# Value products of an attention kernel in 32-column tiles, four side by side

## The chip, the cores and the metric

The kernel runs on all 8 cores of one Trainium2 chip, each core on one sequence of the batch. The metric is the device time in microseconds of the slowest core.

## What is computed

One encoder layer with two attention mixers side by side, for x of 8 x 2048 x 1024. Each mixer has 8 heads of 64 in 2 key-value groups.

```
h = x @ w_in ; qa, ka, va, za, qb, kb, vb, zb, ga, gb = split(h)
ya = softmax over |t-s| <= 128 (qa ka^T / 8 - slope |t-s|, with a sink) @ va      # mixer A
qh, kh = rope(rms_norm(qb)), rope(rms_norm(kb))
yb = softmax over all keys (qh kh^T / 8) @ vb                                     # mixer B
ya = (ya * silu(za)) @ w_proj_a ; yb = (yb * silu(zb)) @ w_proj_b
y  = (sigmoid(ga + b) * ya + sigmoid(gb + b') * yb) @ w_out
out = layer_norm(2**0.25 * x + y) * ln_g + ln_b
```

## The kernel before

The program records every operation with the keys that it reads and writes, in one order, and `Sched.emit` puts it on its engine's queue in that order, with waits on semaphores where an operation needs one of another engine. TensorE's own operations don't wait for each other.

Up to some 88 us the first part makes keys, values and mixer B's queries for all 16 tiles of 128 tokens. VX[:, j, :] holds the values of key block j, 64 columns for each of two key-value groups of either mixer. Then come the attention passes, 16 of mixer B and 16 of mixer A: a pass is (kind, c, Q), with c a pair of heads (one of each key-value group) and Q a block of 512 queries. A pass of B has 16 steps, one for each key block, and a pass of A has 3, each with one or two parts (j, a, b): key block j against the query columns a to b. A batch is two steps of B or one of A. After 586 us there is no attention left.

For a batch the loop over `all_b` does this, and so orders TensorE's queue: scores of the batch after the next (`scores`: two products with 64 rows each, one per head, stationary KB or KA, into a pair of the PSUM banks 0 to 3), the value products of this batch (`pv`, into bank XBK = 4), then, after every fourth step of B and at the end of a pass of A, the denominators' products of the steps since the last (`ones`, into bank YBK = 5), and then a share of dense products from a list (`pump`: projections with 128 x 128 weights, 512 columns each, banks 6 and 7). ScalarE turns the scores of both heads into PT with one exponential (`exp`, 128 x 1024), and VectorE multiplies by the bias in mixer A (`bias`).

`pv` (line 792) makes for each part and each head h one product: stationary the 64 value columns of that head's group, moving PT[:, slot, h, a:b], output the 64 partitions of head h in bank 4. Two such products take two column tiles of TensorE's array. `ones` (line 804) makes for each step four products, one for each head and half f of the 512 queries: stationary ONES (128 x 32), moving 256 columns of PT, output 32 partitions in bank 5. Bank 4 is accumulated over a pass; at its end `epilogue` has VectorE read it into O (line 821), and the first value product of the next pass waits for this. The bank's two halves are tracked apart, as keys pk(XBK, 0) and pk(XBK, 1).

All products are issued by the helper `mm` (line 256), so their rows in the profile have line 257; they are told apart by their tiles: PS<-PT,VX value products, PS<-PT,ONES denominators, PS<-QB,KB and PS<-QA,KA scores, PS<-XT,WROT, PS<-SZ,WR and PS<-WR,T dense ones. The shape behind it (128*64) is rows and columns of the stationary block.

Of the kernel before, what the change touches and what calls it, by code (L numbers as in the profile page):

```python
# [170 lines left out]
def build_program():  # L171
# [17 lines left out]
    with contextlib.ExitStack() as es:  # L189
        def sb(name, shape, dt):  # L190
            return es.enter_context(nc.sbuf_tensor(name, shape, dt))
# [5 lines left out]
        VX = sb("VX", [128, 16, 256], BF16)  # L197
# [3 lines left out]
        PT = sb("PT", [128, 6, 2, 512], BF16)  # L201
# [23 lines left out]
        PS = es.enter_context(nc.psum_tensor("PS", [128, 8, 512], F32))  # L225
# [27 lines left out]
        def pk(b, h=None):  # L253
            return [("PS", b, 0), ("PS", b, 1)] if h is None else [("PS", b, h)]

        def mm(out, lhsT, rhs, start, stop, reads, writes, skip=False):
            s.op("pe", lambda e: e.matmul(out, lhsT=lhsT, rhs=rhs, start=start, stop=stop, skip_group_check=skip),  # L257
                 reads=reads, writes=writes)
# [485 lines left out]
        XBK, YBK = 4, 5  # L744
# [4 lines left out]
        class Step:  # L749
# [42 lines left out]
            def pv(self):  # L792
                vb = 0 if self.kind == "A" else 128
                for n_, (j, a, b) in enumerate(self.parts):
                    for h in range(2):
                        rows = slice(64 * h, 64 * h + 64)
                        if self.kind == "B":
                            sta, sto = self.idx == 0, self.last
                        else:
                            sta, sto = self.idx == 0 and n_ == 0, True  # L800
                        mm(PS[rows, XBK, a:b], VX[:, j, vb + 64 * h:vb + 64 * h + 64], PT[:, self.slot, h, a:b], sta, sto,
                           [("V", j), ("PT", self.slot)], pk(XBK, h), skip=True)

            def ones(self):
                for h in range(2):
# [288 lines left out]
```

How the kernel before makes its waits and increments, by code:

```python
        def run_stream(e, engobj):  # L116
            waited = {}
            def wait(semkey, sem, val):
                if waited.get(semkey, 0) >= val:
                    return
                waited[semkey] = val
                engobj.wait_ge(sem, val)
            for o in streams[e]:
                for d in o.deps:
                    p = ops[d]
                    if p.dma:
                        wait(("d",) + p.dsem, dsems[p.dsem[0]][p.dsem[1]], p.dval)
                    elif self._need_sync(p, o):
                        wait(("e", p.eng), esem[p.eng], p.cnt)
                if o.dma:
                    sem = dsems[o.dsem[0]][o.dsem[1]]
                    if o.dval > 16:
                        wait(("d",) + o.dsem, sem, o.dval - 16)
                    o.fn(engobj).then_inc(sem, 16)
                else:
                    ins = o.fn(engobj)
                    if o.signal:
                        ins.then_inc(esem[e], 1)
            if e in DMA_POOL:
                last = {}
                for o in streams[e]:
                    if o.dma:
                        last[o.dsem] = o.dval
                for k, v in last.items():
                    wait(("d",) + k, dsems[k[0]][k[1]], v)
```

## Time and profile before

| | us |
|---|---|
| median of the runs | 665.65 |
| fastest run | 664.14 |
| profiled execution | 664.49 |
| its span, slowest core | 662.8 |
| spans of the eight cores | 660.6 to 662.8 |
| TensorE busy | 606.9 |
| ScalarE busy | 390.7 |
| VectorE busy | 374.1 |

The profile is of one execution, on its slowest core. Times in it count from the first instruction. Records of matmuls overlap, since they are pipelined: the duration of one is no price. "Idle before" of an engine stands with the one that released it. The chain of waits is the work that ended last, followed back from the last instruction. The granted clock is given as a share of 2.4 GHz; its mean over the cores is 0.983 to 0.988.

### The profile page before, as it was taken

The page shows a single profiled execution, that of the slowest core. Times are in us where ns is not written, and L with a number is a line of the kernel's source. Part 1 is how long each engine was busy: PE and PEld are TensorE (multiplying, and loading weights), DVE is VectorE, ACT ScalarE, POOL GpSimd, SP SyncE. Part 2 cuts the span into 40 slices and gives each one's busy share as a digit, 9 for nine tenths or more (in the row PEclk, how much of TensorE's full clock was granted, in tenths as well). Part 3 has the DMA queues.
Part 4 walks back from the last instruction along what each step waited for, and adds up shares of the span by engine and source line. Part 5 has one row for each costly group of instructions (what it writes and reads, how often), then busy time and mean ns, then how long its engine had stood idle before and what let it go on. Part 6 is the DMA issues. An engine that isn't in the chain of part 4 may idle for free.

```text
span 662.8 us, 13686 instructions; the slowest of 8 cores (660.6 to 662.8 us)
## 1 busy us (share of the span) xinstructions
PE 606.9 (92%) x4440; PEld 233.0 (35%) x4440; DVE 374.1 (56%) x740; ACT 390.7 (59%) x515; POOL 127.1 (19%) x193
## 2 busy tenths in 40 slices
PE   2889988998799999999999999999999999999990
PEld 0356632333233333333333333333333333344440
DVE  3198752234546353546774855366668445498467
ACT  0155678876686667565756576756776677721220
POOL 2268634011001011110131111011211110114022
PEclk9899999999899999999999999999999999999996
DMA  8987809955005444431465624345662423336303
GB/s 124 135 155 107 124 2 173 146 74 116 4 1 97 64 64 65 65 44 22 96 126 98 129 50 89 55 65 96 126 193 65 101 45 49 65 118 142 58 1 128
DMA packets 26773, 57.61 MB, mean 87 GB/s; under 512 B 3024, under 2 KB 5200, under 8 KB 26448
## 3 DMA queue, kind: packets, MB, share of 16 engines
q0 software_dynamic: 21520, 39.36, 39.7%
q1 hardware_dynamic: 5184, 17.38, 7.5%
q8 instruction: 37, 0.61, 0.4%
q14 instruction: 32, 0.26, 0.2%
HBM read 86.65 MB, written 8.39 MB: 143 GB/s over the span
## 4 chain that ended last, share of the span: by engine, by line
PE 78%; DVE 7%; issue 5%; ACT 5%; DMA 3%; POOL 1%; DVEq 0%; ACTq 0%; POOLq 0%
PE PS L257 77%; ACT PT L266 3%; DMA SZ<-ws 2%; DMA XT<-xT 1%; DVE G L272 1%; DVE O L269 1%; ACT G L266 1%; PE PS L405 1%; DVE D L835 1%; DVE T L269 1%; DVE STT L579 0%; DVE SZ L272 0%; DVE QB L272 0%; DVE QA L272 0%; DVE R L840 0%
## 5 line engine op out<-in xcount | busy, mean ns | idle before, releaser
L266 ACT ACTIVATE PT<-PS 128x1024 bf16<-128x1024 f32 (+1 forms) x304 | 293.5, 1017 | 109.3 <-PE PS L257 108.4
L257 PE MATMUL PS<-XT,WROT 128*128 128x512 bf16 x896 | 220.0, 381 | 3.6 <-DVE G L272 3.5
L257 PEld LDWEIGHTS PS<-XT,WROT 128*128 128x128 bf16 x896 | 77.2, 98 | 116.8 <-issue 42.6
L276 POOL DMA_DIRECT2D WROT<-wg x100 | 53.4, 536 | 296.2 <-PE PS L257 295.2
L257 PE MATMUL PS<-PT,VX 128*64 128x512 bf16 (+3 forms) x688 | 99.3, 366 | 10.3 <-DVE O L269 7.6
L257 PE MATMUL PS<-QB,KB 64*128 64x512 bf16 x512 | 80.8, 383 | 5.9 <-ACT PT L266 5.4
L272 DVE SCALAR_TENSOR_TENSOR G<-G,PS 128x512 f32<-128x512 f32 x64 | 43.1, 683 | 73.9 <-PE PS L257 64.2
L266 ACT ACTIVATE G<-PS,CVH 128x512 f32<-128x512 f32 x64 | 44.1, 688 | 64.8 <-PE PS L257 64.8
L257 PE MATMUL PS<-SZ,XT 128*128 128x384 bf16 (+1 forms) x256 | 57.5, 370 | 16.1 <-DMA XT<-xT 15.8
L257 PE MATMUL PS<-SZ,WR 128*128 128x512 bf16 x256 | 63.9, 380 | 1.5 <-ACT G L266 1.2
L257 PE MATMUL PS<-WR,T 128*128 128x512 bf16 x256 | 60.8, 380 | 0.2 <-DVE T L269 0.2
L272 DVE SCALAR_TENSOR_TENSOR SZ<-G,PS 128x512 bf16<-128x512 f32 x32 | 21.9, 686 | 57.4 <-ACT G L266 29.9
L257 PEld LDWEIGHTS PS<-PT,VX 128*64 128x64 bf16 x688 | 25.0, 108 | 73.8 <-issue 73.8
L269 POOL TENSOR_TENSOR SM<-SM,NHALF 128x1 f32<-128x1 f32 x16 | 15.4, 965 | 172.9 <-DVE SM L588 156.5
L257 PE MATMUL PS<-PT,ONES 128*32 128x256 bf16 (+1 forms) x1216 | 47.9, 275 | 0.0
L269 DVE TENSOR_TENSOR O<-PS,SZ 128x512 f32<-128x512 f32 x32 | 22.1, 691 | 36.9 <-PE PS L257 36.2
L257 PEld LDWEIGHTS PS<-QB,KB 64*128 64x128 bf16 x512 | 17.6, 94 | 63.4 <-issue 63.1
L257 PEld LDWEIGHTS PS<-SZ,XT 128*128 128x128 bf16 x256 | 24.6, 101 | 39.0 <-issue 22.1
L269 POOL TENSOR_TENSOR WR<-WR 128x320 f32<-128x320 f32 x32 | 33.0, 1053 | 22.4 <-DVE WR L269 22.4
L269 DVE TENSOR_TENSOR PT<-PT,BIASC 128x1024 bf16<-128x1024 bf16 (+1 forms) x48 | 31.0, 665 | 9.0 <-ACT PT L266 9.0
L269 DVE TENSOR_TENSOR WR<-PS,T 128x512 f32<-128x512 f32 (+1 forms) x64 | 26.8, 481 | 16.0 <-PE PS L257 16.0
L257 PEld LDWEIGHTS PS<-PT,ONES 128*32 128x32 bf16 x1216 | 25.1, 95 | 30.1 <-issue 29.7
(68 smaller groups left out, 439.1 us busy)
## 6 DMA issues: line engine op xcount, KB each, us to landing
WROT<-wg POOLq DMA_DIRECT2D x100, 256.0 KB, 7.2
T<-x SPq DMA_DIRECT2D x8, 512.0 KB, 6.7
out<-T SPq DMA_DIRECT2D x8, 512.0 KB, 3.8
QB<-x SPq DMA_DIRECT2D x6, 512.0 KB, 6.5
out<-QB SPq DMA_DIRECT2D x6, 512.0 KB, 3.1
SZ<-ws POOLq DMA_DIRECT2D x8, 256.0 KB, 9.2
XT<-xT POOLq DMA_DIRECT2D x2, 1024.0 KB, 10.5
WR<-wo POOLq DMA_DIRECT2D x8, 256.0 KB, 19.1
```

The lines of the kernel that those rows point to most:

```text
L257: s.op("pe", lambda e: e.matmul(out, lhsT=lhsT, rhs=rhs, start=start, stop=stop, skip_group_check=skip), reads=reads, writes=writes)
L266: s.op("act", lambda e: e.activation(out=out, in_=in_, func=func, **kw), reads=reads, writes=writes)
L269: s.op(eng, lambda e: e.tensor_tensor(out=out, in0=in0, in1=in1, op=op), reads=reads, writes=writes)
L272: s.op("dve", lambda e: e.scalar_tensor_tensor(out=out, in0=in0, scalar=scalar, in1=in1, op0=op0, op1=op1), reads=reads, writes=writes)
L276: s.op(eng, lambda e: e.dma_start(out=out, in_=in_), reads=reads, writes=writes, dma=True)
L405: s.op("pe", (lambda o_, i_: lambda e: e.transpose(o_, i_, IDENT[:]))(o_, i_), reads=[("QO", i), ("IDENT",), RG_W], writes=pk(bk))
L835: s.op("dve", (lambda q, f, o: lambda e: e.tensor_copy(out=D[32 * q:32 * q + 32, k, f, :], in_=D[32 * o:32 * o + 32, k, f, :]))(q, f, o), ...
```

## The change

`pv` issues four products for each part instead of two. Tile q takes 32 of the value columns, 32q to 32q + 31, and writes partitions 32q to 32q + 31 of bank 4. Tiles 0 and 1 belong to head 0 and stream the same columns of PT, tiles 2 and 3 belong to head 1. Start and stop flags, the keys read and written and the order in the queue are as before; nothing else is edited.

```diff
             def pv(self):
                 vb = 0 if self.kind == "A" else 128
                 for n_, (j, a, b) in enumerate(self.parts):
-                    for h in range(2):
-                        rows = slice(64 * h, 64 * h + 64)
+                    for q in range(4):
+                        h = q // 2
                         if self.kind == "B":
                             sta, sto = self.idx == 0, self.last
                         else:
                             sta, sto = self.idx == 0 and n_ == 0, True
-                        mm(PS[rows, XBK, a:b], VX[:, j, vb + 64 * h:vb + 64 * h + 64], PT[:, self.slot, h, a:b], sta, sto,
-                           [("V", j), ("PT", self.slot)], pk(XBK, h), skip=True)
+                        mm(PS[32 * q:32 * q + 32, XBK, a:b], VX[:, j, vb + 32 * q:vb + 32 * q + 32],
+                           PT[:, self.slot, h, a:b], sta, sto, [("V", j), ("PT", self.slot)], pk(XBK, h), skip=True)
```

## Rows read from the trace of the kernel before

**Rows 1.** The page: TensorE's busy time, share and instructions; the chain's shares.
```profile
PE 606.9 (92%) x4440; PEld 233.0 (35%) x4440; DVE 374.1 (56%) x740; ACT 390.7 (59%) x515; POOL 127.1 (19%) x193
...
PE 78%; DVE 7%; issue 5%; ACT 5%; DMA 3%; POOL 1%; DVEq 0%; ACTq 0%; POOLq 0%
```

**Rows 2.** The chain of waits, 88 to 586 us, shares of that stretch by line.
```profile
by line: PE PS L257 83.2%; issue 5.0%; ACT PT L266 4.0%; DVE G L272 1.2%; DVE O L269 1.1%; ACT G L266 1.1%; DVE D L835 0.8%; DVE SZ L272 0.6%; DVE R L840 0.4%; DVE SZ L269 0.4%; DVE T L269 0.4%; DVE TR L824 0.4%; DVE D L831 0.3%; DVE PT L26
```

**Rows 3.** Stretches: start:end, length, busy us (instructions) per engine, clock, DMA share, GB/s.
```profile
88.00:150.00 62.00, 56.31 (x464) 19.13 (x462) 17.49 (x36) 49.81 (x61) 13.95 (x24) 1.00 0.66 110
150.00:180.00 30.00, 24.20 (x184) 7.76 (x182) 17.02 (x40) 17.88 (x22) 2.12 (x4) 0.94 0.29 57
180.00:586.00 406.00, 396.00 (x3066) 141.06 (x3062) 232.83 (x474) 272.94 (x311) 49.33 (x85) 1.00 0.41 77
```

**Rows 4.** Timeline, 110 to 126 us: start, us, group, count, idle before and releaser.
```profile
121.19 0.39 PE L257 MATMUL PS<-QB,KB 64*128 64x512 bf16 x2 [0.17 <-ACT PT L266]
...
123.91 3.09 ACT L266 ACTIVATE PT<-PS 128x1024 bf16<-128x1024 f32 x3 [0.53 <-PE PS L257]
```

**Rows 5.** Timeline of TensorE, 202.5 to 209 us.
```profile
202.49 0.62 PE L257 MATMUL PS<-PT,VX 128*64 128x512 bf16 x4 [1.25 <-DVE O L269]
203.04 1.68 PE L257 MATMUL PS<-XT,WROT 128*128 128x512 bf16 x7
204.66 0.60 PE L257 MATMUL PS<-QB,KB 64*128 64x512 bf16 x4
205.19 0.62 PE L257 MATMUL PS<-PT,VX 128*64 128x512 bf16 x4
205.75 0.62 PE L257 MATMUL PS<-PT,ONES 128*32 128x256 bf16 x16
206.30 1.69 PE L257 MATMUL PS<-XT,WROT 128*128 128x512 bf16 x7
207.91 0.61 PE L257 MATMUL PS<-QB,KB 64*128 64x512 bf16 x4
208.45 0.62 PE L257 MATMUL PS<-PT,VX 128*64 128x512 bf16 x4
```

**Rows 6.** Timeline of TensorE, end of a pass of mixer A, about 408 us.
```profile
407.70 0.41 PE L257 MATMUL PS<-PT,VX 128*64 128x384 bf16 x4
408.04 0.51 PE L257 MATMUL PS<-PT,ONES 128*32 128x256 bf16 x12
408.48 1.90 PE L257 MATMUL PS<-XT,WROT 128*128 128x512 bf16 x8
```

**Rows 7.** Timeline of TensorE, two runs of dense products, about 475 us.
```profile
474.62 1.04 PE L257 MATMUL PS<-XT,WROT 128*128 128x512 bf16 x4
475.49 0.38 PE L257 MATMUL PS<-WR,T 128*128 128x512 bf16 x1
```

**Rows 8.** Loads of ONES: idle time of the load queue before them, times.
```profile
  issue: 29.7, 80
```

**Rows 9.** Groups by form, value products: form, count, busy us, mean ns, idle before.
```profile
L257 PE MATMUL PS<-PT,VX 128*64 128x512 bf16 x512 | 80.1, 392 | 8.4 <-DVE O L269 7.6 <-ACT WR L266 0.9
...
L257 PE MATMUL PS<-PT,VX 128*64 128x384 bf16 x64 | 11.0, 340 | 1.9 <-DVE PT L269 1.9
...
L257 PE MATMUL PS<-PT,VX 128*64 128x256 bf16 x64 | 6.5, 285 | 0.0
L257 PE MATMUL PS<-PT,VX 128*64 128x128 bf16 x48 | 5.6, 231 | 0.0
```

**Rows 10.** The chain of waits, pieces from 296 to 377 us: start, us, what.
```profile
296.02 9.09 PE PS L257 x68
...
305.29 1.02 ACT PT L266
...
311.15 65.65 PE PS L257 x498
```

**Rows 11.** Timeline of TensorE, about 306 us.
```profile
306.66 0.51 PE L257 MATMUL PS<-PT,ONES 128*32 128x256 bf16 x12
```

**Rows 12.** TensorE's waits over the span: us in total, times, longest.
```profile
PE PS L257 <- DVE O L269: 7.6, 8, 3.5
PE PS L257 <- ACT PT L266: 6.1, 17, 1.0
PE PS L257 <- DVE G L272: 3.7, 5, 1.2
```

## The prediction

> **What bounds the kernel now.** I read the page first. TensorE is busy for 92% of the span and makes up 78% of the chain that ended last [rows 1]. By stages, the products in question lie between 88 and 586 us; there the chain is on TensorE for 83.2% of the time [rows 2]. From 180 to 586 us TensorE is busy 396 of 406 us at full granted clock; from 88 to 150 us ScalarE has the most to do after it (49.8 of 62 us), and there each round waits for an exponential and yet runs through TensorE's work [rows 3, 4]. So time taken from TensorE between 88 and 586 us mostly shortens the kernel, and time off it elsewhere isn't touched.
>
> Busy time can't price a matmul here: a record of 0.38 to 0.39 us overlaps the next. I use the distance from the start of one group to the start of the next [rows 5], and set it against the columns that the group streams. 512 columns at 2.4 GHz (granted clock 1.00) are 0.213 us. Two 64-column tiles side by side stream at once: four value products of 512 columns take 205.75 - 205.19 = 0.56 us, which is 2 x 0.213 + 0.13, not 4 x 0.213. The denominators' products (ones) run four tiles side by side: sixteen of 256 columns take 0.55 us = 4 x 0.107 + 0.12; twelve take 0.44 [rows 6]. These two are the key: the further set of four costs 0.11 us, its own columns and no more, and a fixed 0.12 us stands once per group, whatever its length. Seven dense products: 1.61 = 7 x 0.213 + 0.12. Scores: 0.53 to 0.54 = 0.43 + 0.11. Every group pays about 0.12 us once. Inside a group the loads of weights hide; at its first member they don't.
>
> Is the fixed part paid for the change of tile shape, or for any first load of new weights? Inside the ones group every set of four loads weights as well and pays nothing like it, and between two runs of dense products with different stationary tensors (WROT for a gate, then MT for the output projection), both 128 x 128, four of 512 columns take 475.49 - 474.62 = 0.87 = 4 x 0.213 + 0.02 us [rows 7], so a change of tensor alone isn't paid for. All the groups that pay 0.12 us come after a group of another shape (64 x 128, 128 x 64, 128 x 32, 128 x 128). So it's the shape.
>
> **The change part by part.**
>
> Counts. The ones products are preceded by an unhidden load 80 times [rows 8]: 64 groups in mixer B (16 passes x 4) and 16 in mixer A. Each follows directly on a value group. Value products are 688 [rows 9], that is 344 pairs in 176 groups (128 in B, 48 in A).
>
> (a) Removed: the change of shape between value group and ones group. The two become one run in shape 128 x 32. A value group and a ones group now take 206.30 - 205.19 = 1.11 us for 0.427 + 0.427 us of columns, so 0.26 us of fixed cost; in A 408.48 - 407.70 = 0.78 us for 0.213 + 0.320, so 0.25 us [rows 5, 6]. One run of one shape should keep 0.12 to 0.13 of it. Saved: 0.12 us per ones group. 80 groups give 9.6 us. Not all are on the chain: six of the 80 start while the chain is on ScalarE or VectorE, as the one at 306.66 us, where the chain has left TensorE at 305.11 and comes back at 311.15 [rows 10, 11]. 74 x 0.12 = 8.9 us.
>
> (b) Added: each pair of products becomes a set of four, 688 more matmuls and 688 more loads. Streaming costs nothing if four tiles of 512 columns run as four of 256 do; the columns per set are the same as per pair. What remains is the stagger of the starts. The ones rows bound it: their fixed 0.12 us already holds it and is no larger than the value groups' 0.12 to 0.13. For the 96 value groups with no ones behind them I take nothing. From below, their fixed part falls to the scores' 0.11, -0.01 us each (-1 us in all); from above, two more staggered starts, +0.01 us each (+1 us; the ones' 0.12 against the scores' 0.11).
>
> (c) Entering and leaving otherwise stay: the score group before and the dense group behind are of another shape than either form, and the fixed part is 0.11 to 0.13 us whichever shape is entered.
>
> (d) Nothing is moved. Semaphores stay the same: readers wait for the last writer of each half of the PSUM bank, which is now the second tile of the half. No DMA, no exponential, no eviction changes. Instruction count on TensorE goes from 4440 to 5128 matmuls. Is its issue a new bound? In the ones group sixteen matmuls with sixteen loads start within 0.55 us, 17 ns each, so a prefilled queue delivers far faster than a set of four per 0.213 us asks (27 ns each). Over two B batches (202.49 to 208.45 us) there are 8 score, 8 value, 16 ones and 14 dense matmuls in 5.96 us; they become 54 in about 5.8 us.
>
> A rule of the Trainium skill speaks against that ("TensorE: Matmul & The Clock Gate", on the difference of 56 and 53.3 ns): with hardware decode off the sequencer spends about 62 ns on each matmul, and that binds where the array's work per matmul is shorter. By it a set of four would take 0.248 us instead of 0.213 if nothing were queued ahead, 344 x 0.035 = 12 us in all, and the sum would come to 668.5. The ones rows (34 ns per matmul over a whole group) show that a queue covers this now; the rule's mean over the two batches, 54 x 62 ns = 3.3 us, is under the 5.8 us that they have.
>
> (e) What takes gain back. TensorE waits 7.6 us in 8 places for VectorE's O (the read of the value bank at the end of a pass), and 6.1 us in 17 for the exponentials [rows 12]. Where VectorE's queue sets that moment, an earlier TensorE only waits longer. The chain has left out the parts that are seen now, but a second path may be close behind: I take 10% of the 8.9 us.
>
> Sum: -8.9 + 0 + 0.9 = -8.0 us. The profiled execution took 664.49 us (span 662.8), so 656.5; the median of the runs shown is 665.65, 1.2 above it, the fastest 664.14. I place the forecast half way: 657.
>
> **The rivals.**
>
> *Gain taken back (within 2%).* The waits for O, for G's banks and for the exponentials grow by most of what TensorE saves. For it: the 88 to 150 us stage, where a score group waits for an exponential in each round (121.19 us: 0.17 [rows 4]), and the eight O waits. Against: in that stage ScalarE itself waits 0.53 us for TensorE in the same round (123.91 us), more than the 0.12 saved, and from 311.15 to 376.8 us the chain never leaves TensorE [rows 10]. Half of the gain lost: 660.5; nearly all: 664.
>
> *The shape isn't what is paid (within 2%).* The first load of a group that reads other weights costs 0.12 us in any case. Then (a) brings nothing: 664 to 666. The further sets of ones speak against it.
>
> *Four tiles of one moving block don't run at once (slower).* Before the change, no two tiles that run together read the same columns of PT: the pair reads the two heads, the four of ones read two halves of two heads. After it, two tiles of each set read the same block. If these take turns, every set takes twice its columns: 131,072 columns in B and 23,424 in A [rows 9] make 154,500 / 2.4 GHz = 64 us more, and 720 us results. It decides (over 2% slower, 13.3 us) once a third of that comes about: (13.3 + 8.0) / 64, 0.07 us per set of 512. No row shows such reads; for the overlap speak the ones rows, with four different streams, which ask more of the memory.
>
> *Issue becomes the bound (slower than forecast).* The queue ahead of the array runs dry, and the added products are no longer covered by the streaming of the others. At the rate of the ones group, 0.034 us each, the 688 are worth 23 us: 680 if all are uncovered, 668 if half are; it decides from nine in ten uncovered (21.3 / 23). Against: 46 products in 5.96 us become 54, a sixth more, and the array has 0.11 us of columns for each.
>
> **How the numbers follow.** Forecast 0.72; gain taken back 0.10; shape isn't paid for 0.05; same block in turns 0.06; issue 0.04; 0.03 for a gain above all terms (stage waits that shrink as well, 11 to 14 us). The forecast's own range: from 654 (all 80 groups, 0.13 us each, and the 1 us of (b)) to 660. The range of 8 in 10 takes in half of the taken-back case: 653.5 to 663. About 2% (13.3 us, to 652.3 or 679) is what a measurement of this kernel can tell from no change. Faster by that: 0.05; within: 0.88; slower: 0.07.
>
> **What would show it.** Right: value products as 1376 of form 128*32, the group's first start to the ones' first start 0.43 us instead of 0.56, value and ones together 0.98 to 0.99 instead of 1.11 us; the dense and score groups unchanged; unhidden loads of ones (80 now) gone; TensorE's waits about as now. Wrong: a set of 512 columns that takes over 0.22 us (same block in turns, or issue: the first would show in every set, the second only in dense stretches); or groups as short as forecast and O and exponential waits grown from 7.6 and 6.1 us by the difference. A granted clock below that of before (0.94 from 150 to 180 us, 1.00 around it [rows 3]) would be a cost that stands in none of these.

## The result and the profile after

The changed kernel takes 657.5 us (median of 4 runs, 656.38 to 658.44), against 665.28 for the kernel before, measured beside it. One of the four executions of the kernel before took 759.37 us in the chip's slower state and is left out of that median. The ratio is 0.9878, with a 95% interval of 0.9866 to 0.9890. When the same two kernels were measured once more (`change_again` below) it was 0.9862 (0.9847 to 0.9877), 656.4 us. So the change is worth 8 to 9 us, 1.2 to 1.4%: clear of noise, and within 2%. Forecast were 657.0 us and a gain of 8.0.

The place of [rows 5] in the changed kernel, its timeline of TensorE (start, us, group, count, idle before and releaser):

```profile
202.44 0.62 PE L257 MATMUL PS<-PT,VX 128*32 128x512 bf16 x8 [1.49 <-DVE O L269]
202.99 1.69 PE L257 MATMUL PS<-XT,WROT 128*128 128x512 bf16 x7
204.60 0.61 PE L257 MATMUL PS<-QB,KB 64*128 64x512 bf16 x4
205.14 0.61 PE L257 MATMUL PS<-PT,VX 128*32 128x512 bf16 x8
205.58 0.61 PE L257 MATMUL PS<-PT,ONES 128*32 128x256 bf16 x16
206.12 1.68 PE L257 MATMUL PS<-XT,WROT 128*128 128x512 bf16 x7
207.74 0.61 PE L257 MATMUL PS<-QB,KB 64*128 64x512 bf16 x4
208.28 0.61 PE L257 MATMUL PS<-PT,VX 128*32 128x512 bf16 x8
```

The reader is to see two things. Eight value products take 205.58 - 205.14 = 0.44 us up to the ones, where four took 0.56; value and ones together take 206.12 - 205.14 = 0.98 us, where they took 1.11. And the lone value group is unchanged: 202.99 - 202.44 = 0.55 us, with four tiles of 512 columns side by side. Scores and dense products take what they took. The end of a pass of mixer A, to be read beside [rows 6]:

```profile
404.40 0.40 PE L257 MATMUL PS<-PT,VX 128*32 128x384 bf16 x8
404.62 0.50 PE L257 MATMUL PS<-PT,ONES 128*32 128x256 bf16 x12
405.06 1.25 PE L257 MATMUL PS<-XT,WROT 128*128 128x512 bf16 x5
```

0.66 us instead of 0.78. The unhidden loads of ONES, 29.7 us of idle load queue in 80 places [rows 8], are gone: no such entry stands any more in the view of that tile. TensorE's waits over the span, to be read beside [rows 12], and the stretches beside [rows 3]:

```profile
PE PS L257 <- DVE O L269: 7.7, 8, 2.9
PE PS L257 <- ACT PT L266: 5.8, 15, 1.0
PE PS L257 <- DVE G L272: 4.1, 5, 1.4
```

```profile
150.00:180.00 30.00, 24.98 (x230) 8.29 (x227) 16.40 (x40) 18.51 (x23) 2.12 (x4) 0.94 0.32 67
180.00:580.00 400.00, 388.33 (x3628) 143.96 (x3626) 233.60 (x474) 273.23 (x311) 49.35 (x85) 1.00 0.41 78
```

On this core the three waits moved by 0.4 us at most, in either direction, and the granted clock is 0.94 and 1.00 as before.

For a finer reading I took the stretch from the start of the first to the start of the last value or ones product of each core. It leaves out the loads at the start, which differ from core to core (on the core shown, the first value product starts at 91.8 us here and at 89.1 before). Within it, each distance between the starts of neighbouring sets is split (a set is the products that run side by side in the tiles of one shape; a 128 x 128 product is a set by itself): the columns of the first at 2.4 GHz; the remainder up to 0.13 us where the shape changes (a switch; of a longer remainder 0.10 us goes here); the remainder up to 0.06 us in one shape; and what is left, waits and slow clock. On core 5:

| kernel | stretch | columns | switches (count) | in one shape | waits |
|---|---|---|---|---|---|
| before | 493.9 | 397.9 | 59.4 (591) | 9.3 | 27.4 |
| changed | 484.2 | 396.4 | 52.0 (511) | 8.1 | 27.7 |

80 switches fewer make 7.4 us, and the distances in one shape some 1.2 us less. The 1.5 us in the columns are a matter of sorting: a second 64-column product that starts late is counted as a set of its own. Where a product counts as beside the one ahead of it whenever it starts within 0.03 us of it, the columns are 395.9 us in both kernels, the switches 59.6 and 52.0, the distances in one shape 10.9 and 8.4, and the waits 27.6 and 27.8. Over the eight cores the stretch has a median of 493.8 us before and 484.6 after, 9.2 us less. A second trace of the changed kernel has 485.4, so that the gain in the stretch is 8.4 to 9.2 us.

### The profile page after: what moved, and what is told of

It reads as the page before. It is cut to its first block, busy times and chain, and to the rows that moved or that the text cites. A ratio compares the mean times of both kernels' runs of the same rounds, so it can differ in the third digit from the quotient of the medians.

```text
span 656.5 us, 15062 instructions; the slowest of 8 cores (651.8 to 656.5 us)
## 1 busy us (share of the span) xinstructions
PE 599.5 (91%) x5128; PEld 237.8 (36%) x5128; DVE 374.1 (57%) x740; ACT 390.4 (59%) x515; POOL 127.2 (19%) x193
## 4 chain that ended last, share of the span: by engine, by line
PE 77%; DVE 9%; issue 5%; ACT 4%; DMA 3%; POOL 1%; DVEq 0%; ACTq 0%; POOLq 0%
PE PS L257 76%; DMA SZ<-ws 3%; ACT PT L266 3%; DVE G L272 1%; DVE O L269 1%; ACT G L266 1%; DVE T L269 1%; DVE D L835 1%; PE PS L405 1%; DVE QB L272 1%; DVE STT L579 1%; DVE WR L269 0%; DVE SZ L272 0%; DVE QA L272 0%; DVE R L840 0%
## 5 line engine op out<-in xcount | busy, mean ns | idle before, releaser
L257 PE MATMUL PS<-PT,VX 128*32 128x512 bf16 (+3 forms) x1376 | 98.0, 359 | 10.4 <-DVE O L269 7.7
L257 PE MATMUL PS<-SZ,XT 128*128 128x384 bf16 (+1 forms) x256 | 59.7, 380 | 16.3 <-DMA XT<-xT 15.5
L257 PEld LDWEIGHTS PS<-PT,VX 128*32 128x32 bf16 x1376 | 21.7, 94 | 73.8 <-issue 73.7
L257 PEld LDWEIGHTS PS<-PT,ONES 128*32 128x32 bf16 x1216 | 32.0, 97 | 15.0
```

## The experiments

Each kernel is told by its edit to the loop over batches or to `pv`, in a shortened diff; the edit is to the changed kernel where nothing else is said. Ratios are to the kernel before, measured beside it; "stretch" is the median over the cores of the stretch above. Two traces of one kernel differ in it by up to 0.8 us.

### Narrow tiles in the joined groups alone, and in the lone ones alone

```diff
-            def pv(self):
+            def pv(self, nt=4):          # nt tiles of 128 // nt columns
...
+            joined = len(owed) + len(bt) == 4 or bt[-1].last
             for st in bt:
-                st.pv()
+                st.pv(4 if joined else 2)     # joined_only; (2 if joined else 4): lone_only
```

> Value products in 32-column tiles only in the 80 groups that the denominators' products follow directly, 64-column tiles in the other 96. Shape theory (a change of tile shape costs 0.12 us once per group): nearly the whole gain, 7.3 to 8.0 us under the kernel before, ratio about 0.988 to 0.989, and within 0.6 us of the full change; value and ones together 0.985 us in B. Rival (narrow tiles are themselves faster): about 80/176 of the gain, 3.7 us. Rival (the first load of other weights is paid for, whatever the shape): no gain from joining.

> The complement: 32-column tiles only in the 96 value groups with dense products behind them, 64-column tiles where the ones follow. Shape theory: 96 x 0.006 us = 0.6 us at most, ratio 0.999 to 1.000; the 80 unhidden loads of ONES are back. Rival (narrow tiles are themselves faster): 96/176 of the gain, 4.4 us.

joined_only: ratio 0.9876 (0.9862 to 0.9889), 657.91 us, stretch 484.8. lone_only: 0.9994 (0.9984 to 1.0004), 665.77 us, stretch 493.4. Timeline of TensorE of the first:

```profile
201.12 0.62 PE L257 MATMUL PS<-PT,VX 128*64 128x512 bf16 x4 [1.37 <-DVE O L269]
201.67 1.68 PE L257 MATMUL PS<-XT,WROT 128*128 128x512 bf16 x7
203.29 0.61 PE L257 MATMUL PS<-QB,KB 64*128 64x512 bf16 x4
203.82 0.61 PE L257 MATMUL PS<-PT,VX 128*32 128x512 bf16 x8
204.27 0.61 PE L257 MATMUL PS<-PT,ONES 128*32 128x256 bf16 x16
204.81 1.47 PE L257 MATMUL PS<-XT,WROT 128*128 128x512 bf16 x6
```

A lone 64-column group that takes 0.55 us stands here in one kernel with a joined pair of groups that takes 0.99. The whole gain is in the 80 groups with ones behind them, 9.0 us of the stretch; the 96 others give 0.4. So narrow tiles bring next to nothing in themselves. The rival that any first load is paid for falls: the step from value to ones products changes the stationary tensor and the PSUM bank in every one of these kernels. From 128 x 64 to 128 x 32 it costs 0.099 us over the columns in the kernel before, and within 128 x 32 it costs 0.003 us in the changed kernel (medians of the starts, core 5).

### More ones groups: paid for before, free after

```diff
-            if len(owed) == 4 or bt[-1].last:
+            if (bt[-1].kind == "B" and len(owed) == 2) or bt[-1].last:
```

On the kernel before, and on the changed one:

> The kernel before, with the denominators' products in mixer B issued after every batch of two steps instead of after every second batch: the same products in 128 groups of 8 instead of 64 of 16, so 64 more changes of shape. Shape theory: 64 x 0.12 = 7.7 us more on TensorE, 6.5 to 7.7 us slower (ratio 1.010 to 1.012). Rival (the work of the ones, not the change of shape, is what is paid): no change.

> The same edit on the changed kernel. The ones groups now have the shape of the value group ahead of them, so shape theory: no change against the changed kernel (657.5, ratio to the kernel before 0.987 to 0.989). Rival (each group of ones pays for itself): 6.5 to 7.7 us slower than the changed kernel, about 665.

before_ones_each: ratio 1.0055 (1.0041 to 1.0068), 669.68 us, stretch 497.5, which is +3.7. after_ones_each: 0.985 (0.9835 to 0.9865), 656.0 us, stretch 483.3, which is -1.3 against the changed kernel. Before the change the sign was right and the size was not: 3.7 instead of 6.5 to 7.7. On the changed kernel no change was expected, and it became 1.3 us shorter. The loads of ONES in before_ones_each show that the price of a switch isn't what was missed:

```profile
  issue: 55.9, 144
```

144 unhidden loads instead of 80, and 66.1 us in 655 switches instead of 59.4 in 591: +6.7 us. What came back is a wait. Between 88 and 150 us TensorE waits for the exponentials

```profile
PE PS L257 <- ACT PT L266: 4.7, 12, 1.0
```

in the changed kernel, and in after_ones_each

```profile
PE PS L257 <- ACT PT L266: 2.6, 6, 0.8
```

(in before_ones_each 1.9 us; before 4.8). With sixteen ones every second batch, a round without them was too short for ScalarE and one with them too long; eight in each round even that out. That reason is argued from the lists of waits and not tested by itself. So the pair agrees in both parts: 64 more groups cost 6.7 us of switches where the shapes differ and none where they don't (511 switches in either changed kernel), and the kernels get back 2.9 and 2.1 us of waits for exponentials. In the changed one 0.8 us of it returns as waits for O (8.5 us instead of 7.7).

### Value and ones groups kept apart by a dense product

```diff
             if len(owed) == 4 or bt[-1].last:
+                ahead = pump(1)
                 for st in owed:
```

> The kernel before, with one dense product (128 x 128, 512 columns) taken from the list and issued between the value group and the ones group; the share issued later is one less. Shape theory: one more change of shape for each of 80 ones groups, 80 x 0.12 = 9.6 us more on TensorE, of which some 1 us is taken out of waits: 674, ratio 1.012 to 1.014. Rival (only loads of new weights are paid, shape or not): no change.

> The same edit on the changed kernel: value and ones groups have one shape again, but no longer stand together. Shape theory: two more changes of shape for each of 80 groups, so the gain is gone and the time is that of the same edit on the kernel before within 1 us, about 674 (ratio 1.011 to 1.014). Rival (narrow value tiles are faster in themselves): some 8 us under that one, about 666.

On the kernel before: ratio 1.0248 (1.0219 to 1.0277), 681.11 us, stretch 509.5. On the changed kernel: 1.0227 (1.0207 to 1.0248), 679.65 us, stretch 508.6. A dense product with the ones behind it, in the second:

```profile
255.63 0.61 PE L257 MATMUL PS<-PT,VX 128*32 128x512 bf16 x8
256.18 0.39 PE L257 MATMUL PS<-SZ,WR 128*128 128x512 bf16 x1
256.50 0.62 PE L257 MATMUL PS<-PT,ONES 128*32 128x256 bf16 x16
```

The lone dense product takes 0.32 us, its 0.213 and a switch, and the value group ahead of it is back at 0.55. With one product between the groups the changed kernel loses its gain: the two kernels stand 0.9 us apart in the stretch where they stood 9.2. That was the question, and the rival with narrow tiles faster in themselves falls again. The absolute size was missed: +15.7 us instead of 9.6. 80 switches are 8.7 of it (68.1 us in 671 instead of 59.4 in 591), and 7.3 are waits (34.7 instead of 27.4): for the bias products 5.3 us instead of 1.9, for ScalarE's G 4.5 instead of 1.2, and others. They don't stand at the lone product itself: on core 5 it starts 0.10 us past the columns ahead of it in the median of the 80 places, and only twice more than 0.13 us (0.35 and 0.47). The waits that grew are those between two dense products of PS<-SZ,WR for ScalarE's G, 5.4 us in 7 places instead of 1.8 in 3, and those of mixer A's value products for VectorE's bias products, 5.9 us in 4 places instead of 2.0 in one. The edit doesn't make the next share one less, as the expectation has it: the share is worked out anew from what is left of the window's list, so dense products are issued sooner altogether, and other ones meet ScalarE and VectorE. That this is the reason wasn't tested.

### Issue: the same columns in twice the products

```diff
-                for n_, (j, a, b) in enumerate(self.parts):
-                    for q in range(4):
+                for n_, (j, a0, b0) in enumerate(self.parts):
+                    mid = (a0 + b0) // 2
+                    for f, (a, b) in enumerate([(a0, mid), (mid, b0)] if b0 - a0 > 128 else [(a0, b0)]):
+                        for q in range(4):       # start flag only where f == 0
```

> The changed kernel with every value product of more than 128 columns cut in two halves of its columns: 1152 more matmuls and loads in the same shape, the same columns. Shape theory with issue hidden: each further set of four costs 0.002 us over its columns, 288 sets, +0.6 us against the changed kernel (657.5), ratio to the kernel before 0.988 to 0.990; a lone group of four sets takes 0.55 us as before. Rival (issue of matmuls at 0.034 us each is what TensorE lives on): up to 1152 x 0.034 = 39 us slower.

halves: ratio 0.9886 (0.9863 to 0.9908), 657.27 us, stretch 485.4. (The edit makes 1280 more products, not the 1152 of the expectation: the parts of 256 columns are cut too.)

```profile
202.58 0.62 PE L257 MATMUL PS<-PT,VX 128*32 128x256 bf16 x16
203.02 0.61 PE L257 MATMUL PS<-PT,ONES 128*32 128x256 bf16 x16
203.57 1.69 PE L257 MATMUL PS<-XT,WROT 128*128 128x512 bf16 x7
```

32 products with 32 loads in 0.99 us, 15 ns each. At 0.034 us a product 1280 would have cost 44 us; the stretch is 0.8 us longer than in the changed kernel's first trace and as long as in its second. TensorE's issue isn't the bound here.

### Fewer switches: mixer A's steps two and one

```diff
-                n = 1 if steps[i].kind == "A" else 2
+                n = 2 if steps[i].kind == "B" or steps[i].idx == 0 else 1
...
-            if len(owed) == 4 or bt[-1].last:
+            if (bt[-1].kind == "B" and len(owed) == 2) or bt[-1].last:
```

> The changed kernel with ones after every batch in mixer B, and with mixer A's passes of three steps in batches of two and one instead of one, one and one: 16 batches fewer, each with three changes of shape (score, value, dense). Shape theory: 16 x 3 x 0.12 = 5.8 us less on TensorE than with ones after every batch alone (656.0), if no wait takes it: 650.5 to 652, ratio 0.977 to 0.979. Rival (value products then wait for two exponentials and VectorE's bias product, 2 us each): the waits grow by the gain or more, 656 to 660.

a_in_pairs: ratio 1.0195 (1.0171 to 1.0219), 676.98 us, stretch 504.9: 21 us more than with ones after every batch alone. The switches fell as reckoned, from 511 to 460 and by 5.1 us. The waits rose from 27.3 to 54.2 us. The list of TensorE's waits and one place of its timeline:

```profile
PE PS L257 <- ACT PT L266: 32.1, 22, 3.9
```

```profile
338.52 0.38 PE L257 MATMUL PS<-QB,KB 64*128 64x512 bf16 x2
340.51 0.39 PE L257 MATMUL PS<-QB,KB 64*128 64x512 bf16 x2 [1.61 <-ACT PT L266]
340.84 0.62 PE L257 MATMUL PS<-PT,VX 128*32 128x128 bf16 x16
```

The batches now put three steps of scores close together; the third needs a pair of banks that an exponential still reads. On core 5, 29.5 us of the waits stand between two score products, against 4.7 us with ones after every batch alone. So the rival was right that waits take more than the gain. It had the wrong products waiting (the value products, where it is the scores) and was too small in size (656 to 660).

### The change beside ones after every batch, and ones after every batch of both mixers

The first two kernels are those already shown, all three on one chip. The third:

```diff
-            if len(owed) == 4 or bt[-1].last:
+            if owed:
```

> The changed kernel once more, on the same chip as the next two: ratio to the kernel before 0.986 to 0.989, value to last value or ones product 484 to 485 us.

> The changed kernel with ones after every batch in mixer B. Theory: no switch is added, and the waits for the exponentials between 88 and 150 us fall by some 3 us, of which about half comes back as waits for VectorE: 1 to 2 us under the changed kernel. Rival (the difference seen between two chips' jobs was chance): within 0.5 us of it.

> The changed kernel with ones after every batch in both mixers (three groups per pass of A in place of one, each joined to its value group). Theory: as the last one, and no change of shape is added either; in A there is little wait for exponentials to save: 0 to 1 us under it. Rival (each ones group has a price of its own, whatever its neighbours): 32 groups x 0.12 = 3.8 us over it.

| kernel | median, us | ratio to before (95% interval) | stretch |
|---|---|---|---|
| change_again | 656.4 | 0.9862 (0.9847 to 0.9877) | 485.4 |
| ones_each_again | 655.52 | 0.985 (0.9836 to 0.9863) | 483.4 |
| ones_always | 662.86 | 0.9958 (0.9945 to 0.997) | 491.3 |

The ratio of change_again is as expected, and its stretch is 0.4 us over the 484 to 485 that was expected. Ones after every batch of B beats it in the stretch, by 2.0 us and on each of the eight cores (482.1 to 484.1 against 484.3 to 486.5); against the first trace of the changed kernel it is 1.2 us. In the total the medians are 0.9 us apart and the intervals overlap, so it isn't settled there. It's the fastest kernel that was run.

ones_always missed both theories. It has 511 switches in 52.1 us, like the others, so a ones group has no price of its own. It is 7.3 us slower than ones_each_again, 7.9 in the stretch, and this is waits (36.8 us against 27.4 on core 5). A new one heads the difference:

```profile
PE PS L257 <- DVE TR L824: 4.4, 8, 0.6
```

```profile
401.64 0.44 DVE L824 STREAM_TRANSPOSE TR<-PS 128x256 f32<-128x256 f32 x1
401.71 0.12 PEld L257 LDWEIGHTS PS<-PT,VX 128*32 128x32 bf16 x8 [0.21 <-issue]
401.71 0.40 PE L257 MATMUL PS<-PT,VX 128*32 128x128 bf16 x8
...
402.20 0.13 PEld L257 LDWEIGHTS PS<-PT,ONES 128*32 128x32 bf16 x4 [0.37 <-issue]
402.23 0.29 PE L257 MATMUL PS<-PT,ONES 128*32 128x256 bf16 x4
```

With ones behind the first step of a pass of A, they need bank 5 while VectorE still transposes the last pass's denominators out of it (401.64 + 0.44 = 402.08). Held back to the pass's end, they came long after. The list above puts 4.4 us in 8 places down to this. The starts show more: on core 5 the first ones product of 15 of the 16 passes of A comes 0.146 to 0.147 us after the end of the transposition, and these places are 7.7 us of the 9.4 by which the waits grew.

## Why the prediction was right

*What bounds.* That TensorE's time between 88 and 586 us is the kernel's time held: the stretch shortened by 8.4 to 9.2 us. From the end of its last product to the end of the span there are 79.6 us before and 79.7 after (medians of the cores). Ahead of it there are 88.0 to 89.1 us before and 87.8 to 91.8 after, which differs from core to core and from run to run more than with the edit.

*The fixed part is paid for the shape.* The step on which all hung. Joined groups alone bring all of the gain, a dense product between them takes it away, and more ones groups cost 6.7 us of switches before and none after. One thing isn't told apart: whether the 0.10 us are the array running empty or the first load that isn't hidden, since the two stand in one place in every kernel. And the prediction took two things as one: of the 0.12 us that it gave to each change of shape, the change is 0.10, and the rest is a second set that starts late (the table in the last section).

*(a)* Forecast 0.12 us per ones group, 9.6 in all, 8.9 of it on the chain. The groups show 1.11 - 0.98 = 0.13 in B and 0.78 - 0.66 = 0.12 in A; joined_only shows 9.0 us in the stretch. The size is right. By the medians on core 5 a value group with its ones group gains 0.120 us: 0.096 at the switch between them, 0.014 at the value group's second set, and 0.011 at the ones group's second set, which is no longer a second one; 0.001 is lost on leaving the ones.

*(b)* Forecast 0, bounds -1 and +1. lone_only: -0.4 us for 96 groups. By the medians each gains 0.014 us at its second set and loses 0.008 where it is left for the dense products (0.109 instead of 0.102), 0.6 us in all.

*(d)* Issue as no bound: in halves 1280 more products cost at most 0.8 us. The rule of the Trainium skill that spoke against it ("TensorE: Matmul & The Clock Gate", 62 ns per matmul with hardware decode off) would have cost 12 us by the prediction's estimate, and they did not come. The rule itself isn't put to the test: no run here shows which way of decoding was on. In halves 32 products in a row take 31 ns each, and the densest 96 take 57 ns each (near 186 us on core 5), but over two batches (202.04 to 207.89 us) its 70 products have 84 ns each, more than the rule asks.

*(e)* Forecast 0.9 us taken back. On the six cores whose traces have all their matmul records, the waits in the stretch have a median of 27.6 us before, 28.5 after, and 28.9 in the second trace of the changed kernel. So 0.9 to 1.3 us were taken back. The reason was another than the one given: the waits for O and for the exponentials, which were to grow, have medians that moved by 0.3 us at most, and what grew are small amounts of several others, of which G's banks with 0.4 us are the largest. The a_in_pairs and ones_always runs show how large the waits get once the order is changed, so 0.9 held for an edit that moves nothing and would not for another.

*The rivals.* Four tiles of which two stream the same block run at once: behind a set of 512 columns the next of the group starts after 0.213 + 0.013 us, where it started after 0.213 + 0.027 with two tiles. Shape not paid for, issue, and gain taken back are answered above. The price of the rival with the same block was reckoned with 23,424 columns in A; the rows give 23,552, which leaves the 64 us as they are.

*The total.* 8.0 us were forecast; the medians of the two measurements are 7.8 and 9.2 us apart, and the stretch says 8.4 to 9.2. That 657.5 us stand so close to 657 is in part luck. The forecast was put half way between two levels of the kernel before that lie 1.2 us apart, and the total is read on the slowest core: which core that is, and when its loads let it start, varies by more than the 0.5 us. In the profiled execution the cores span 651.8 to 656.5 us.

## What to carry to other kernels

Count the changes of tile shape in TensorE's queue, not only its columns: here 591 of them at 0.10 us were 59 us of 494. Where two neighbours can take one shape with the same columns per unit of time, the change between them costs nothing that counts (0.003 us a step here); a narrower tile without such a neighbour brought next to nothing here (0.4 us for 96 groups). Taking switches out by another order of work is a different thing: it moves scores, exponentials and the reads of banks too, and lost 21 us for 5 in one case.

## What the hardware showed that was not expected

The second set of a group starts late as well, and in one shape more than in the others. These are the us by which the next set starts later than the columns ahead of it ask (medians of the starts on core 5, before for 128 x 64, after for the others):

| | 128 x 128 | 64 x 128 | 128 x 64 | 128 x 32 |
|---|---|---|---|---|
| second set of a group | 0.013 | 0.013 | 0.027 | 0.013 |
| third and later sets | 0.003 | 0.003 | none | 0.002 |
| first set of the next group, of another shape | 0.096 to 0.099 | 0.096 | 0.099 to 0.102 | 0.108 to 0.109 |

So a group pays 0.10 us for its shape and 0.01 to 0.03 us more if it has a second set. Why the 128 x 64 shape pays double there is open. It isn't the width of the loads by itself: the dense and score sets load 128 columns and pay 0.013.

The half-speed stretch between 150 and 180 us moved, with the same mean of 0.94. Before, TensorE ran at full speed behind an idle time of 1.86 us at 163 us, and at half speed behind one of 3.55 us (granted clock 1.00 from 163.4 to 165 us, 0.50 from 173.3 to 174.5):

```profile
163.47 0.82 PE L257 MATMUL PS<-XT,WROT 128*128 128x512 bf16 x3
...
172.09 1.46 PE L257 MATMUL PS<-XT,WROT 128*128 128x512 bf16 x3
```

After, three dense products are slow behind the first idle time (1.85 us), and fast behind the second (2.88 us; granted clock 0.50 from 166 to 167 us, 1.00 from 173.9 to 175):

```profile
164.62 1.34 PE L257 MATMUL PS<-XT,WROT 128*128 128x512 bf16 x3
...
173.99 0.82 PE L257 MATMUL PS<-XT,WROT 128*128 128x512 bf16 x3
```

Three take 165.89 - 164.62 = 1.27 us where they take 0.75 at full speed. Which of two idle times is followed by the lower clock can't be read off their lengths in these two traces: before it is the longer one, after it the shorter.
